# An inverse by blocks: four 32x32 diagonal tiles for levels 1 to 4, and the state's sums round the four quarters

### What does this kernel compute?

```python
def wkv7_scan(r, w, k, v, kk, a):
    def step(state, inp):
        r_t, w_t, k_t, v_t, kk_t, a_t = inp
        sa = jnp.einsum('bhvk,bhk->bhv', state, -kk_t)
        state = (state * w_t[:, :, None, :]
                 + sa[..., None] * (kk_t * a_t)[:, :, None, :]
                 + v_t[..., None] * k_t[:, :, None, :])
        return state, jnp.einsum('bhvk,bhk->bhv', state, r_t)
    ...
    _, out = lax.scan(step, state0, xs)
```

### What does the change do?

Levels 1 to 4 only fill the 32x32 diagonal blocks of the 64x64 inverse, so they are now kept as 32 columns of 128 partitions: each product of 64x64 becomes two of 32x32, on four diagonal tiles of the array in place of two, and masked copies, ACT copies and transposes cover [128, 4, 32] in place of [128, 4, 64]. Level 5 multiplies only the off-diagonal block in stage Y, and before its stage T two new masked copies spread the four blocks into a wide tile (`WIDE`). The state's sums (step s) and reads (ru) are the same products in another order, in which consecutive ones go to different quarters of the array. The tables and the fills of the step tiles follow.

```diff
--- before.py
+++ after.py
@@ -82,10 +82,13 @@
     t["before"] = (r[:, None] < r[None, :]).astype(np.float32)
 
     q, m = r[:, None] % 64, r[None, :64]
-    for k in range(6):
-        a, b = q >> k, m >> k
-        lower = (a == b + 1) & (b % 2 == 0)
-        t[f"level{k}"] = (lower if k else (b == a + 1) & (a % 2 == 0)).astype(np.float32)
+    t["level0"] = ((m == q + 1) & (q % 2 == 0)).astype(np.float32)
+    for k in range(1, 5):
+        a, b = (r[:, None] % 32) >> k, r[None, :32] >> k
+        t[f"level{k}"] = ((a == b + 1) & (b % 2 == 0)).astype(np.float32)
+    t["level5"] = np.tile((q >= 32).astype(np.float32), (1, 32))
+    t["ident_rows"] = (r[:, None] % 32 == r[None, :32]).astype(np.float32)
+    t["own_blocks"] = (q // 32 == m // 32).astype(np.float32)
     t["ident_blocks"] = (q == m).astype(np.float32)
     t["before_blocks"] = (q < m).astype(np.float32)
     t["upto_blocks"] = (q <= m).astype(np.float32)
@@ -2049,8 +2052,13 @@
     XT = [[at(f"d_inverse_turned{i}{t}", [128, 4, 64], F32, PH + 108 + 2 * i + t) for t in range(2)]
           for i in range(2)]
 
-    STEPS_I = at("d_steps", [128, 10, 4, 64], F32, PH + 96)
-    YI = [[STEPS_I[:, 2 * k + t, :, :] for t in range(2)] for k in range(5)]
+    XI_BLOCKS, T_BLOCKS = [[[xi[:, 0:2, :].rearrange("p a (b s) -> p (a b) s", b=2) for xi in pair] for pair in both_of]
+                           for both_of in (XI, [[at(f"d_turned_blocks{t}", [128, 2, 64], F32, PH + 104 + 0.5 * t)
+                                                 for t in range(2)]])]
+    STEPS_I = at("d_steps", [128, 8, 4, 32], F32, PH + 96)
+    YI = [[STEPS_I[:, 2 * k + t, :, :] for t in range(2)] for k in range(4)]
+    LAST_I = at("d_last_steps", [128, 2, 4, 64], F32, PH + 100)
+    WIDE = at("d_turned_wide", [128, 2, 4, 64], F32, PH + 102)
     T0 = [at(f"d_first{t}", [128, 4, 64], F32, (81, 86)[t])[:, :, :] for t in range(2)]
     R0 = at("d_right", [128, 2, GW], F32, 64)
     WW = at("d_removed", [128, 2, GW], F32, 66)
@@ -2063,13 +2071,16 @@
     OO = at("d_o", [128, 2, GW], F32, PH + 112)
     P1 = at("d_p1", [128, 2, GW], F32, PH + 114)
     P2 = at("d_p2", [128, 2, GW], F32, PH + 116)
-    D_TABLES = 9 * 64 + 128 + 6
+    D_TABLES = 10 * 64 + 6
     d_tables = at("d_tables", [128, D_TABLES], F32, PH + 74)
-    lev = d_tables[:, 0:6 * 64].rearrange("p (k s) -> p k s", k=6).bitcast(mybir.dt.int32)
-    ident_b = d_tables[:, 6 * 64:7 * 64]
-    both = d_tables[:, 7 * 64:9 * 64]
-    centred = d_tables[:, 9 * 64:9 * 64 + 128]
-    spans = d_tables[:, 9 * 64 + 128:D_TABLES]
+    first_lev = d_tables[:, 0:64].bitcast(mybir.dt.int32)
+    lev = [d_tables[:, 64 + 32 * k:96 + 32 * k].bitcast(mybir.dt.int32) for k in range(5)]
+    ident_rows = d_tables[:, 224:256]
+    own_blocks = d_tables[:, 256:320].bitcast(mybir.dt.int32)
+    ident_b = d_tables[:, 320:384]
+    both = d_tables[:, 384:512]
+    centred = d_tables[:, 512:640]
+    spans = d_tables[:, 640:D_TABLES]
     DSM = at("d_small", [128, 3, 64], F32, PH + 76.78125)
     OT = at("d_gated", [128, 2, D], F32, PH + 80)
     OH = [at(f"d_o_high{c}", [128, 4, S], F32R, PH + x) for c, x in enumerate((16, 42, 58, 0))]
@@ -2110,7 +2121,7 @@
         "first_copy": ["0", "1"],
         "first_vec": ["0X0", "0X1"],
         "level_vec": [
-            x for k in range(1, 6) for x in (f"{k}Y0", f"{k}Y1", *((f"{k}X0", f"{k}X1") if k < 5 else ()))],
+            *(f"{k}{x}" for k in range(1, 5) for x in ("Y0", "Y1", "X0", "X1")), "4W0", "4W1", "5Y0", "5Y1"],
         "state_pe": ["r0", "w", "xq", "s", "p1", "p2", "o0", "ru"],
         "state_act": ["r0", "w", "xq", "o0"],
         "state_vec": ["u1", "g1", "rx13", "g2", "rx2", "u2", "u3", "o0", "o1"],
@@ -2374,8 +2385,14 @@
     def bcast4(m):
         return m.unsqueeze(1).to_broadcast([128, 4, 64])
 
+    def blocks4(m):
+        return m.unsqueeze(1).to_broadcast([128, 4, 32])
+
     def level_bank(t):
         return PS[t][:, 0:256].rearrange("p (h s) -> p h s", h=4)
+
+    def block_bank(t):
+        return PS[t][:, 0:128].rearrange("p (h s) -> p h s", h=4)
 
     def fill(pe, count):
 
@@ -2394,43 +2411,71 @@
             pe.wait_ge(sem("w_high_made"), 2 * plan["odd_out"].g0 + 1)
         fill(pe, (LATER_FILL if n else FIRST_FILL).get((k, stage), 0))
         for t in range(2):
-            x = T0[t] if k == 1 else XT[n % 2][t]
             if stage == "Y":
                 await_step(pe, "level_vec" if k > 1 else "first_vec", f"{k - 1}X{t}", n)
                 if k == 1 and n >= 1:
                     await_step(pe, "level_act", f"5T{t}", n - 1)
             else:
                 await_step(pe, "level_vec", f"{k}Y{t}", n)
-            for h in range(4):
-                for b in range(2):
-                    s = slice(64 * b, 64 * b + 64)
-                    if stage == "Y":
-                        left, right = MB[n % 2][t][s, h, 0:64], XI[n % 2][t][s, h, :]
-                    else:
-                        left, right = YI[k - 1][t][s, h, :], x[s, h, :]
-                    op = pe.matmul(PS[t][s, 64 * h:64 * h + 64], left, right, start=True, stop=True)
+            if k < 5:
+                op = block_products(pe, n, k, stage, t)
+            else:
+                for h in range(4):
+                    for b in range(2):
+                        if stage == "Y":
+                            upper, lower = slice(64 * b, 64 * b + 32), slice(64 * b + 32, 64 * b + 64)
+                            op = pe.matmul(PS[t][lower, 32 * h:32 * h + 32], MB[n % 2][t][upper, h, 32:64],
+                                           XI_BLOCKS[n % 2][t][upper, h, :], start=True, stop=True)
+                        else:
+                            s = slice(64 * b, 64 * b + 64)
+                            op = pe.matmul(PS[t][s, 64 * h:64 * h + 64], LAST_I[s, t, h, :], WIDE[s, t, h, :],
+                                           start=True, stop=True)
             op.then_inc(sem("level_pe"), 1)
+
+    def block_products(pe, n, k, stage, t):
+
+        for h in range(4):
+            for i in range(4):
+                s, own = slice(32 * i, 32 * i + 32), slice(32 * (i % 2), 32 * (i % 2) + 32)
+                if stage == "Y":
+                    left = MB[n % 2][t][s, h, own]
+                    right = XI[n % 2][t][s, h, own] if k == 1 else XI_BLOCKS[n % 2][t][s, h, :]
+                else:
+                    left = YI[k - 1][t][s, h, :]
+                    right = T0[t][s, h, own] if k == 1 else T_BLOCKS[0][t][s, h, :]
+                op = pe.matmul(PS[t][s, 32 * h:32 * h + 32], left, right, start=True, stop=True)
+        return op
 
     def level_act(act, n, k, stage):
         if stage == "T":
             for t in range(2):
                 await_step(act, "level_pe", f"{k}T{t}", n)
-                act.activation(XT[n % 2][t][:, :, :], level_bank(t), ACT.Copy).then_inc(sem("level_act"), 1)
+                out, src = (T_BLOCKS[0][t], block_bank(t)) if k < 5 else (XT[n % 2][t][:, :, :], level_bank(t))
+                act.activation(out, src, ACT.Copy).then_inc(sem("level_act"), 1)
 
     def level_vec(vec, n, k, stage):
         inc = lambda op: op.then_inc(sem("level_vec"), 1)
-        flat = lambda x: x[:, :, :].rearrange("p h s -> p (h s)")
+        flat = lambda x: x.rearrange("p h s -> p (h s)")
+        if k == 5 and stage == "Y":
+            if n == 0:
+                vec.wait_ge(sem("steps_filled"), 5)
+            for t in range(2):
+                inc(vec.copy_predicated(WIDE[:, t, :, :].rearrange("p h (c s) -> p h c s", c=2),
+                                        own_blocks.rearrange("p (c s) -> p c s", c=2).unsqueeze(1)
+                                        .to_broadcast([128, 4, 2, 32]),
+                                        T_BLOCKS[0][t].unsqueeze(2).to_broadcast([128, 4, 2, 32])))
         for t in range(2):
             if k == 0:
                 continue
             if stage == "Y":
                 await_step(vec, "level_pe", f"{k}Y{t}", n)
-                if n == 0 and t == 0 and k <= 4:
-                    vec.wait_ge(sem("steps_filled"), k)
-                inc(vec.copy_predicated(YI[k - 1][t], bcast4(lev[:, k, :]), level_bank(t)))
+                if n == 0 and t == 0:
+                    vec.wait_ge(sem("steps_filled"), k if k < 5 else 6)
+                inc(vec.copy_predicated(YI[k - 1][t] if k < 5 else LAST_I[:, t, :, 0:32], blocks4(lev[k - 1]),
+                                        block_bank(t)))
             elif k < 5:
                 await_step(vec, "level_act", f"{k}T{t}", n)
-                inc(vec.transpose(flat(XI[n % 2][t]), flat(XT[n % 2][t])))
+                inc(vec.transpose(flat(XI_BLOCKS[n % 2][t]), flat(T_BLOCKS[0][t])))
 
 
     def first_copy(vec, n, t):
@@ -2439,7 +2484,7 @@
             await_step(vec, "level_pe", f"1T{t}", n - 1)
         else:
             vec.wait_ge(sem("identities_made"), 1)
```

(77 more changed lines are left out.)

### What did one profiled run look like?

How to read it: one execution, slowest core, us unless ns; L and a number is a source line. 1 busy time by engine, 2 the same in 40 slices (tenths; PEclk the granted TensorE clock), 3 DMA queues, 4 the chain that set the end, 5 groups by cost and what they waited for, 6 DMA issues and landing times.

```text
span 2531.6 us, 39190 instructions
## 1 busy us (share of the span) xinstructions
PE 2464.4 (97%) x16044; PEld 2053.1 (81%) x16044; DVE 1499.4 (59%) x1985; ACT 1251.9 (49%) x1663; POOL 186.5 (7%) x218
## 2 busy tenths in 40 slices
PE   8999999999999999999999999999999999998898
PEld 7886888888888888887888888878788888887786
DVE  5457554584656666666444545445767555687766
ACT  5446444474555555555444444544545445565442
POOL 2002000000000000000000100000000001143330
PEclk9999999999999999999999999999999999999999
DMA  8756666655655555556555655545466677322352
GB/s 264 244 167 134 210 203 203 198 188 188 211 170 196 195 183 179 172 198 233 197 187 197 198 194 183 163 137 173 167 232 218 215 232 251 104 66 62 109 183 101
DMA packets 238570, 462.43 MB, mean 183 GB/s; under 512 B 10064, under 2 KB 32281, under 8 KB 236768
## 3 DMA queue, kind: packets, MB, share of 16 engines
q1 hardware_dynamic: 219280, 421.62, 50.5%
q0 software_dynamic: 18576, 38.28, 5.4%
q10 hardware_dynamic: 576, 0.53, 0.1%
HBM read 445.66 MB, written 14.74 MB: 182 GB/s over the span
## 4 chain that ended last, share of the span: by engine, by line
PE 47%; DVE 4%; ACT 2%; issue 1%; DVEq 0%; ACTq 0%
PE bank L418 12%; PE bank L420 12%; PE bank L419 12%; PE bank L2411 2%; PE bank L2481 1%; DVE d_products L2368 1%; PE bank L2823 1%; PE bank L2508 1%; PE bank L463 0%; PE bank L465 0%; PE bank L464 0%; ACT w_high L268 0%; PE bank L2239 0%; DVE d_steps L2430 0%; PE bank L2545 0%
## 5 line engine op out<-in xcount | busy, mean ns | idle before, releaser
L274 DVE TENSOR_TENSOR w_low<-raw,w_high 128x1024 fp32r<-128x1024 f32 x768 | 929.2, 1222 | 783.8 <-ACT w_high L268 783.0
L268 ACT ACTIVATE w_high<-raw 128x1024 fp32r<-128x1024 f32 x768 | 804.6, 1057 | 911.1 <-PE bank L420 888.1
L418 PE MATMUL bank<-w_high,b_h_high 128*128 128x512 f32 x696 | 272.9, 392 | 0.0
L420 PE MATMUL bank<-w_high,b_h_low 128*128 128x512 f32 x696 | 271.1, 390 | 0.0
L419 PE MATMUL bank<-w_low,b_h_high 128*128 128x512 f32 x696 | 270.8, 389 | 0.0
L418 PE MATMUL bank<-w_high,a_h_high 128*128 128x512 f32 (+1 forms) x632 | 243.8, 386 | 0.0
L420 PE MATMUL bank<-w_high,a_h_low 128*128 128x512 f32 (+1 forms) x632 | 242.8, 384 | 0.0
L419 PE MATMUL bank<-w_low,a_h_high 128*128 128x512 f32 (+1 forms) x632 | 242.7, 384 | 0.0
L418 PE MATMUL bank<-w_high,c_x_high 128*128 128x512 f32 x496 | 195.3, 394 | 0.0
L420 PE MATMUL bank<-w_high,c_x_low 128*128 128x512 f32 x496 | 193.2, 390 | 0.0
L419 PE MATMUL bank<-w_low,c_x_high 128*128 128x512 f32 x496 | 193.0, 389 | 0.0
(11 more groups left out here) (463 smaller groups left out, 3782.8 us busy)
## 6 DMA issues: line engine op xcount, KB each, us to landing
raw<-in_w_up SPq DMA_DIRECT2D x88, 1024.0 KB, 5.1
raw<-in_w_in SPq DMA_DIRECT2D x75, 1024.0 KB, 5.2
raw<-in_ev_w_in SPq DMA_DIRECT2D x48, 1024.0 KB, 5.1
raw<-in_w_down SPq DMA_DIRECT2D x44, 1024.0 KB, 5.0
raw<-in_w_out SPq DMA_DIRECT2D x16, 1024.0 KB, 5.0
raw<-in_ev_w_out SPq DMA_DIRECT2D x16, 1024.0 KB, 5.0
raw<-in_od_w_r SPq DMA_DIRECT2D x16, 1024.0 KB, 5.6
raw<-in_od_w_k SPq DMA_DIRECT2D x16, 1024.0 KB, 5.0
```

Of the source, the lines that this page charges most:

```text
L268: act.activation(wh[n % 4][:, :, 0:width], raw_half, ACT.Copy).then_inc(sem("w_high_made"), 1)
L274: vec.tensor_tensor(wl[n % 4][:, :, 0:width], raw_half, wh[n % 4][:, :, 0:width].bitcast(F32), ALU.subtract).then_inc(sem("w_low_made"), 1)
L418: pe.matmul(b, xh, wh[n][:, k % 2, 0:width], start=(c == 0 and k == 0), stop=False)
L420: mm = pe.matmul(b, xl, wh[n][:, k % 2, 0:width], start=False, stop=(c == j.chunks - 1 and k == 3))
```

### What were the times without the change?

| what | value |
|---|---|
| median of 3 runs | 2,534.69 us (2,532.08 to 2,538.26) |
| profiled execution | 2,533.41 us, span 2,531.6 us |
| mean granted TensorE clock | 0.992 of full speed |
| PE busy | 2,464.4 us (97%), 16,044 products and 16,044 weight loads |
| DVE busy | 1,499.4 us (59%) |
| ACT busy | 1,251.9 us (49%) |
| the chain that ended last | PE 47%, DVE 4%, ACT 2%, issue 1% |
| level products (L2411) in that chain | 2% of the span |

### Did it help?

Slower: a run takes 1.0% more time than it did.

The change makes the kernel slower: 2,557.6 us (median of 4 runs, 2,554.98 to 2,562.0) against 2,535.05 us (4 runs), a ratio of 1.0101 with a 95% interval of 1.0087 to 1.0115. That is 22.6 us more.

A forecast was written before the change was run, and what follows sets the result against it. PE was taken to bound the recurrent stage (26.01 of 28.23 us a group), DVE close behind (24.28). PE giving up 2.4 and DVE 2.0 became 1.7 us a group, about 13 over eight: 2,521 us, range 2,504 to 2,545.

The forecast's parts named there:

- PE gives up 2.4 us a group: Recurrent stage, PE: 0.3 us saved in each of nine stages plus 0.5 in the sums, less 0.8 for tile-size changes.
- the single stage: One level stage on four tiles: 7 to 15 ns for each of 64 instructions, 0.45 to 0.95 us where 0.93 was.
- DVE gives up 2.0 us a group: Recurrent stage, DVE: ten masked copies and eight transposes lose 0.16 us each, 2.9 us; two new copies give back 0.9.
- Since the two engines alternate I take 1.7 us a group: Recurrent chain of PE and DVE, DVE becoming the fuller: 1.7 us a group saved, about 13 us over eight.
- The strongest way to the slower side: Each group's 512 more PE instructions make PE run out more often: 2.5 us a group net loss, 2,555 us; chance 0.22.
- The state's sums round the four quarters: State's sums, 1.96 us before, reordered over the array's quarters: 0.5 us a group less on PE.
- Changes of tile size: PE in each group: some eight more changes of tile size at 0.1 us each cost 0.8 us, priced by no row.

### Why was the prediction wrong?

The prediction said 2,521 us, 2,504 to 2,545, and gave 0.67 to faster. Measured were 2,557.6 us, 22.6 more than before.

The main cause: PE ran out of instructions. They reach it in blocks of 256, one packet of the queue q8 each. The change gives PE 4,096 more of them, 16 blocks, and each level stage on the small tiles uses 128 (products and weight loads) in 0.75 us, where it used 64 in 1.15 us. PE's stands, idle time in which nothing in the program holds it, rose from 11.6 to 38.7 us in the recurrent stage, and the stage from 247.9 to 274.0 us: +27.1 us of stands against +26.1 of time. The stands come at multiples of 128 products and 128 weight loads, and each of the 19 over 0.3 us ends 1.26 to 1.54 us after such a packet has landed. Cutting the instructions with tiles, level stages and streamed columns kept (the state's products made wider, 1,280 instructions less) gave back 13.8 us. Halving the block products, which brings the count to that of before but takes work away too, gave 2,519.3 us, 13.8 less than before.

Second comes the granted clock. It took back most of what the small tiles gave up, which is why the loss is as large as the stands: PE was busy at half clock for 50.1 us of the stage in place of 16.6. If half of the difference is time lost, that is at most some 17 us, an estimate; no run separates it from the stands. In each of the five longest of them the clock fell to half.

Point by point:

- "PE gives up 2.4 us a group": the single stage was foreseen well, 7 to 15 ns for each of 64 products; measured 9 ns ((0.75 - 0.19) / 63, of which 0.19 is the time of one). Over eight groups that was to be 19 us less of PE time; its busy time fell by 3.5. The busy times of the lines (which overlap) show both sides: the level products gave up 23.9 us (95.7 to 71.8) and the state's sums 5.2, together more than foreseen, and PE's other products took 14.6 more. Two lines of the state's products alone went from 22.1 to 30.5 us. A stand of 2.27 us was followed by a stretch at a granted clock of 0.64 (2,251.2 to 2,256 us), and over the stage the clock is 0.89 in place of 0.97.
- "DVE gives up 2.0 us a group": measured 1.6 (182.9 to 169.9 us over eight). The copies fell from 438 to 296 ns, close to the 280 taken; the new wide copies took 506 ns in place of 440. The size was about right and bought nothing, since DVE then waited longer for products of PE and for ACT's copies of them: its waits before the narrow copies and transposes rose from 31 to 59 us.
- "Since the two engines alternate I take 1.7 us a group", 13 us in all: the step that failed. It turned busy time given up into time won, and put the stands on instructions at nothing in the sum; they took 27.1 us more. It also called DVE the fuller engine after the change, against its own numbers (26.0 less 2.4 leaves PE 23.6 us a group, 24.3 less 2.0 leaves DVE 22.3); measured over the stage, PE was busy for 214.7 us and DVE for 169.9. PE wasn't free to run faster: of its 29.7 us without work in the stage before, 11.6 were stands and 17.8 waits for DVE. Counting the instructions between two of the stands (128 and 128) would have shown the block, and with it that twice the instructions in two thirds of the time must stand more often.
- The strongest way to the slower side, more instructions and more stands, 2,555 us, was the right mechanism and came within 2.6 us. Its 2.5 us a group weren't worked out from a row, so that it came so close is in part luck. What was wrong was its chance, 0.22: the gain and this loss spring from the same edit, so the loss wasn't a side risk.
- The state's sums round the four quarters do run faster (1.95 us to 1.62), but alone, in the kernel before, the order is worth nothing that can be told: 2,530.8 against 2,533.1 us, ratio 0.9991 (0.9982 to 1.0001).
- Changes of tile size, priced at 0.8 us a group, and a lower clock are not enough for the loss: with both there and half of the block products the kernel was faster than before. What the changes of tile size cost by themselves wasn't measured.

The loads of the next group make the stands longer. With those of groups 3 to 7 cut to 16 of 128 partitions, the changed kernel took 2,537.0 us (20.5 less) and the kernel before 2,520.9 (12.8 less), and the four stands of about 4 us shrank to at most 1.6. Some 70% of the loss, 16.1 of 22.6 us, remains with small loads. It is the start of the packet that the loads put off, not its duration: with hardly any other traffic (a DMA share of 0.05 or less) a packet started 1.05 and 1.07 us after PE had entered a block, with a share of 0.82 2.80 us after, and before the stand of 4.65 us, with a share of 0.77, 4.82 us after, while the packets took 0.88 to 1.43 us throughout the stage. Why the start is put off, no run shows.

### What carries over to other kernels?

Count instructions as a resource: cutting small products into smaller ones on more tiles makes PE draw instructions faster, and idle time of PE that the profile puts down to "issue" is the sign that the supply may already be short. Count the instructions from one such stand to the next; if the number repeats (256 here), and if a packet of the instruction queue lands just before each stand ends, each added block has a price. Here five blocks taken away gave 13.8 us, of which 5.3 were stands. How much a block costs depends on how fast PE uses it. Make fewer, wider products where the layout allows, and keep bulk loads away from stretches of short instructions.

### What did the runs show of the hardware?

- An fp32 product of 32 columns on a 64x64 tile, with its weight load, takes as long as one of 64 columns: with two diagonal tiles 32 against 30 ns from one instruction to the next. Cutting the products so cost 57.7 us. On four 32x32 tiles the same number of products started 9 ns apart.
- PE's instructions come in packets of 256, and PE goes on 1.26 to 1.54 us after the packet has landed (25 stands of the two kernels). With hardly any other traffic one block lasted 3.47 us from its first product to that of the next (2,260.56 to 2,264.03 us, DMA share 0.02): the next packet started after 1.07 us, took 0.88, and PE went on 1.53 after it. A block used in 3.0 us was so followed by 1.08 us of standing; blocks used in 3.8 us on average were followed by hardly any.
- With loads in motion the packet starts later, but hardly takes longer: a block used in 4.75 us (DMA share 0.85) was followed by 0.81 us of standing, and during a burst of loads one used in 2.7 us was followed by 4.65 us.
- The kernel with more PE instructions but slower ones (64x64 tiles, products cut in two) stood only 12.3 us on issue, against 38.7 with as many fast ones: the rate counts, not the number alone.
